# Three of eight token tiles combined on TensorE with diagonal weight matrices

### What does this kernel compute?

```python
def rms_norm(x, g):
    xf = x.astype(jnp.float32)
    y = xf * lax.rsqrt(jnp.mean(xf * xf, axis=-1, keepdims=True) + EPS)
    return (y * g.astype(jnp.float32)).astype(x.dtype)
...
        y = hier_moe(u2, router_coarse_w[l], router_coarse_b[l], router_fine_w[l], router_fine_b[l],
                     moe_w_gate[l], moe_w_up[l], moe_w_down[l])
        h = h + gate2[:, None, :] * y
    return rms_norm(h, norm_f_g)
```

### What does the change do?

TensorE sums tiles 1, 3 and 5 into two PSUM banks each: the identity times `hf`, then, for each of the two expert rows, a diagonal matrix of that tile's weights times the rows. VectorE builds the six diagonal matrices of 128x128 after the last expert tile. ScalarE and VectorE read those three tiles from PSUM. The rows of each tile have a semaphore of their own (in the first four, one that also counted the load of `x`, renamed for that), VectorE's order of combining and finishing is new, and the stores go in the order 0 to 7.

```diff
@@ sizes and names
-        OUT_ORDER = (1, 3, 0, 4, 2, 5, 6, 7)
+        PE_SUM = (1, 3, 5)
+        sum_bank = {1: 4, 3: 6, 5: 0}
...
+        pick_w = ar(12288 + 2 * D + 2 * J * 1024, 2 * len(PE_SUM) * P).rearrange("p (i k m) -> p i k m", k=2, m=P)
+
+        def summed(j):
+            if j in PE_SUM:
+                return ps[:, sum_bank[j]:sum_bank[j] + 2, :].rearrange("p b n -> p (b n)")
+            return hf[:, j, :]
@@ sync
-            load(hf, h_rows, "h_again")
+            load(hf, h_rows, "closing_in")
...
-            load(gf_bc, bcast(a["norm_f_g"], D), "gf_in")
+            load(gf_bc, bcast(a["norm_f_g"], D), "closing_in")
...
             for j in range(J):
                 for k in range(2):
-                    load(ycomb[2 * j + k], y_v[k][:, j, :], f"ycomb_in{j // 2}")
-            for j in OUT_ORDER:
+                    load(ycomb[2 * j + k], y_v[k][:, j, :], f"rows_in{j}")
+            for j in range(J):
@@ tensor, at its end
+            pe.wait_ge(sem("closing_in"), 32)
+            for t in PE_SUM:
+                for half in range(2):
+                    mm(ps[:, sum_bank[t] + half, :], ident[:, :], hf[:, t, HALF * half:HALF * half + HALF], start=True, stop=False)
+            pe.wait_ge(sem("pick_w_done"), 2 * len(PE_SUM))
+            for i, t in enumerate(PE_SUM):
+                pe.wait_ge(sem(f"rows_in{t}"), 48 if t < J // 2 else 32)
+                for k in range(2):
+                    for half in range(2):
+                        last = mm(ps[:, sum_bank[t] + half, :], pick_w[:, i, k, :], ycomb[2 * t + k][:, HALF * half:HALF * half + HALF], start=False, stop=(k == 1))
+                last.then_inc(sem("pe_summed"), 1)
@@ scalar
-                act.wait_ge(sem("combined"), j + 1)
+                if j in PE_SUM:
+                    act.wait_ge(sem("pe_summed"), PE_SUM.index(j) + 1)
+                else:
+                    act.wait_ge(sem("combined"), j - sum(t < j for t in PE_SUM) + 1)
                 if j:
                     act.wait_ge(sem("ssq3_done"), j)
-                fn(gf_tmp, hf[:, j, :], ACT.Square, scale=1.0 / D ** 0.5, accum_out=ssq[:, j:j + 1]).then_inc(sem("ssq3_done"), 1)
+                fn(gf_tmp, summed(j), ACT.Square, scale=1.0 / D ** 0.5, accum_out=ssq[:, j:j + 1]).then_inc(sem("ssq3_done"), 1)
@@ vector
-            dve.wait_ge(sem("gf_in"), 16)
-            dve.wait_ge(sem("h_again"), 16)
+            dve.wait_ge(sem("closing_in"), 32)
+            dve.wait_ge(sem("tiles_done"), inner * 2 + 4)
+            for i, t in enumerate(PE_SUM):
+                for k in range(2):
+                    v.tensor_scalar(pick_w[:, i, k, :], ident[:, :], wsave[:, k, t:t + 1], None, ALU.mult).then_inc(sem("pick_w_done"), 1)
+
             def combine(t):
-                dve.wait_ge(sem(f"ycomb_in{t // 2}"), 64)
-                v.scalar_tensor_tensor(hf[:, t, :], ycomb[2 * t], wsave[:, 0, t:t + 1], hf[:, t, :], ALU.mult, ALU.add).then_inc(sem("first_added"), 1)
-                dve.wait_ge(sem("first_added"), t + 1)
+                dve.wait_ge(sem(f"rows_in{t}"), 48 if t < J // 2 else 32)
+                step(v.scalar_tensor_tensor(hf[:, t, :], ycomb[2 * t], wsave[:, 0, t:t + 1], hf[:, t, :], ALU.mult, ALU.add))
                 v.scalar_tensor_tensor(hf[:, t, :], ycomb[2 * t + 1], wsave[:, 1, t:t + 1], hf[:, t, :], ALU.mult, ALU.add).then_inc(sem("combined"), 1)
             def finish(j):
-                if j not in POOL_OUT:
-                    dve.wait_ge(sem("rstd3_done"), j + 1)
-                    v.scalar_tensor_tensor(hf[:, j, :], hf[:, j, :], rstd[:, j:j + 1], gf_bc, ALU.mult, ALU.mult).then_inc(sem("out_dve"), 1)
-
-            for t in range(J):
-                combine(t)
-                if t >= 2:
-                    finish(t - 2)
-            finish(J - 2)
-            finish(J - 1)
+                dve.wait_ge(sem("rstd3_done"), j + 1)
+                v.scalar_tensor_tensor(hf[:, j, :], summed(j), rstd[:, j:j + 1], gf_bc, ALU.mult, ALU.mult).then_inc(sem("out_dve"), 1)
+
+            combine(0)
+            combine(2)
+            combine(4)
+            finish(1)
+            combine(6)
+            finish(3)
+            combine(7)
+            for j in range(4, J):
+                finish(j)
```

More of the change, by code:

```diff
@@ L294, in _ @@
             for q in range(J // 2):
-                load(h[:, 2 * q:2 * q + 2, :], x_v[:, 2 * q:2 * q + 2, :], f"x_in{q}")
+                load(h[:, 2 * q:2 * q + 2, :], x_v[:, 2 * q:2 * q + 2, :], f"rows_in{q}")
             for k in range(KD):
@@ L536, in inverse_rms @@
                 gp.tensor_tensor(rstd[:, j:j + 1], rstd[:, j:j + 1], half_neg, ALU.pow).then_inc(sem("rstd3_done"), 1)
-            pool.wait_ge(sem("gf_in"), 16)
+            pool.wait_ge(sem("closing_in"), 32)
             for j in range(J):
@@ L853, in _ @@
             for j in range(J):
-                act.wait_ge(sem(f"x_in{j // 2}"), 16)
+                act.wait_ge(sem(f"rows_in{j // 2}"), 16)
                 if j:
```

### What did one profiled run look like?

One profiled execution on the slowest core, in us unless ns is written; L12 is line 12 of the kernel. 1 busy time (PEld: TensorE's weight loads), 2 busy tenths in 40 slices (PEclk: granted clock), 3 DMA queues, 4 the chain that ended last, 5 costly groups with the idle time before them and its releaser, 6 DMA issues.

```text
span 1222.4 us, 23776 instructions
## 1 busy us (share of the span) xinstructions
PE 1028.7 (84%) x9589; PEld 599.5 (49%) x9590; DVE 435.7 (36%) x973; ACT 141.2 (12%) x264; POOL 264.6 (22%) x395
## 2 busy tenths in 40 slices
PE   2699999999999999999954998999999995647930
PEld 0475444445434444454542666666666763324620
DVE  6962324476361211232344222322222221101338
ACT  6302220001110000011120000000000000000003
POOL 1200040050000000000001343444444432213326
PEclk9899999999999999999966999999999998778975
DMA  8700035424430126811186899999999999999845
GB/s 336 269 1 1 1 92 155 129 61 128 129 91 29 43 57 278 314 69 69 69 324 274 336 370 423 423 422 378 422 424 423 422 421 425 425 427 424 355 184 239
DMA packets 81316, 301.42 MB, mean 247 GB/s; under 512 B 13921, under 2 KB 55137, under 8 KB 67181
## 3 DMA queue, kind: packets, MB, share of 16 engines
q1 hardware_dynamic: 71008, 273.42, 56.7%
q0 software_dynamic: 7680, 18.89, 4.0%
q10 hardware_dynamic: 2589, 8.57, 1.7%
HBM read 279.15 MB, written 23.20 MB: 247 GB/s over the span
## 4 chain that ended last, share of the span: by engine, by line
PE 76%; DMA 12%; DVE 5%; issue 3%; POOL 2%; ACT 1%; SPq 1%; POOLq 0%; DVEq 0%; ACTq 0%
PE ps L552 41%; PE ps L787 22%; PE ps L797 10%; DMA arena<-in_moe_w_up_dram 8%; DMA arena<-in_w_mod_dram 2%; DVE pad L1034 1%; SPq L284 1%; PE ps L754 1%; PE ps L637 1%; DMA sg<-u_rows,read_now 1%; PE ps L570 1%; DVE H L1034 1%; DMA arena<-y_rows 1%; POOL small L535 0%; DVE arena L1505 0%
## 5 line engine op out<-in xcount | busy, mean ns | idle before, releaser
L552 PE MATMUL ps<-arena 128*128 128x512 f32 (+3 forms) x1376 | 522.0, 539 | 4.3 <-DMA arena<-in_w_proj_ssm_dram 2.0
L552 PEld LDWEIGHTS ps<-arena 128*128 128x128 f32 x1376 | 252.4, 194 | 263.4 <-issue 254.0
L787 PE MATMUL ps<-arena,gate_bc 128*32 128x256 f32 x4480 | 268.4, 393 | 66.1 <-DMA arena<-in_moe_w_up_dram 38.0
L787 PEld LDWEIGHTS ps<-arena,gate_bc 128*32 128x32 f32 x4480 | 173.8, 113 | 151.4 <-issue 86.1
L1436 DVE STREAM_TRANSPOSE gate_bc<-sg 128x256 f32<-128x256 f32 x80 | 52.2, 653 | 309.0 <-PE ps L787 296.6
L797 PE MATMUL ps<-arena,gate_bc 128*32 128x256 f32 x2240 | 135.3, 379 | 0.0
L797 PEld LDWEIGHTS ps<-arena,gate_bc 128*32 128x32 f32 x2240 | 86.1, 110 | 34.8
L513 POOL DMA_INDIRECT y_rows<-sg,write_now x80 | 81.5, 1019 | 73.6 <-POOL write_now L510 70.0
L505 POOL DMA_INDIRECT sg<-u_rows,read_now x80 | 79.8, 998 | 63.1 <-POOL read_now L502 62.3
L1003 ACT ACTIVATE gate_bc<-ps 128x128 f32<-128x128 f32 x80 | 22.2, 277 | 487.0 <-PE ps L787 487.0
L482 POOL TENSOR_SCALAR small<-small 128x1 f32<-128x1 f32 x8 | 1.5, 190 | 338.6 <-ACT sg L973 338.6
(11 more groups left out here) (237 smaller groups left out, 594.6 us busy)
## 6 DMA issues: line engine op xcount, KB each, us to landing
arena<-in_moe_w_gate_dram SPq DMA_DIRECT2D x24, 2048.0 KB
arena<-in_moe_w_up_dram SPq DMA_DIRECT2D x24, 2048.0 KB
arena<-in_moe_w_down_dram SPq DMA_DIRECT2D x24, 2048.0 KB, 19.0
arena<-in_w_mod_dram SPq DMA_DIRECT2D x32, 512.0 KB, 3.5
H<-in_moe_w_gate_dram SPq DMA_DIRECT2D x8, 2048.0 KB
H<-in_moe_w_up_dram SPq DMA_DIRECT2D x8, 2048.0 KB
pad<-in_moe_w_down_dram SPq DMA_DIRECT2D x8, 2048.0 KB, 28.3
arena<-in_w_mod_dram SPq DMA_DIRECT2D x8, 1024.0 KB, 20.4
```

What stands on the lines that cost most here:

```text
L552: last = mm(out, lhsT, rhs, start=(i == 0), stop=(i == len(pairs) - 1))
L787: last = mm(ps[TS * c:TS * c + TS, 0, 0:2 * P], xT[:, k, :], e_gu[s][:, :, k, P * c:P * c + P], start=(k == 0), stop=(k == KD - 1))
```

### How long did it take before?

| what | value |
|---|---|
| median of 3 runs (lowest, highest) | 1223.02 us (1221.04, 1226.32) |
| profiled execution, its own time | 1224.26 us |
| span of the trace | 1222.4 us |
| busy over the span: PE / DVE / ACT / POOL | 1028.7 / 435.7 / 141.2 / 264.6 us |
| last TensorE matmul ends | 1173.4 us |
| last VectorE instruction ends | 1219.3 us |
| from 1176 us on: DVE combining passes (L1498, L1500), 16 | 10.2 + 10.3 us, mean 1279 and 1285 ns |
| DVE products (L1505), 6 | 11.7 us, mean 1972 ns |
| ACT squares (L1016), 8, each with a read of the sum | 1052 + 186 ns |
| ACT scalings (L1019), 2 | mean 1148 ns |
| POOL inverse roots (L535, L536), 8 | mean 1078 + 1138 ns |
| POOL gain products (L531), 2 | mean 2337 ns |

### What was predicted before the run?

The prediction took VectorE to bound the closing stage: 7.7 us of passes and a 2.5 us earlier start, less waits for rows and GpSimd's chain, save 4.1 to 6.0 us, giving 1218 us, range 1213 to 1223.

### Faster or slower?

The edit hardly moved the run time (-0.35%).

The changed kernel takes 1217.0 us (median of 22 runs, 1212.51 to 1226.39), the kernel before 1222.33 us (22 runs, 1217.09 to 1226.85). The ratio is 0.9965, with a 95% interval of 0.9948 to 0.9982: 2.2 to 6.4 us less. The two medians lie 5.3 us apart, inside that interval.

A forecast was written before the change was run, and what follows sets the result against it.

The forecast's parts named there:

- VectorE sets the end: Closing stage: VectorE hardly rests from 1185.1 us to its last product at 1218.03; six passes fewer take away 7.7 us.
- 2.5 us earlier start: First combining pass: tile 0 starts on its own two loads, 1.05 MB less, an estimated 2.5 us earlier, about 1182.7.
- Waits for rows of tiles 2 and 4, 2.4 us each: VectorE's passes: tiles land every 2.5 us, so VectorE waits about 2.4 us before tile 2 and again before tile 4.
- TensorE's clock: TensorE's three sums: full clock or 0.55, the low one more likely because TensorE idles between its pieces.
- full-clock case: TensorE's sums ready about 1189, 1193.5 and 1199 us, never last; VectorE ends near 1213.3.
- A sum's cost: One tile's four matmuls on TensorE: 3.5 us at full clock, about 7 us at a clock of 0.55.
- The stage's length: Closing stage: VectorE ends near 1213.3 or 1215.2 us, before 1219.3; 4.1 to 6.0 us saved.
- low-clock case: TensorE's sums ready about 1192, 1199 and 1206 us, pushing back squares and inverse roots; VectorE ends near 1215.2.
- Two slow instructions beside GpSimd's products, 2.1 us each: VectorE in the closing stage: two products or passes beside GpSimd's gain products stay slow, 2.1 us each.
- VectorE stands before the product of tile 3: Tile 3's square waits on ScalarE for tile 2's scaling, which waits for GpSimd's gain product; no size given.
- the prediction's way to a slower kernel: Fixed square order makes later tiles wait for half-clock sums, slow passes double: about 1225 us or no gain; slower 0.08.

### Why was the prediction right, and what it had wrong?

The prediction was 1218 us, 5 us less than before; measured were 1217.0 us, 2.2 to 6.4 us less by the interval. The largest chance stood on a change within 0.5%, and that came (0.35%). The main cause of the gain is that TensorE takes six of VectorE's 22 passes and products in the closing stage (from the issue of the first load of expert rows to VectorE's last instruction): that stage went from 41.9 to 35.6 us, with VectorE busy 23.0 us instead of 31.5. With the single-tile waits alone it took 39.3 us, with these and the new order but no sums on TensorE 39.7, with the sums but paired waits 37.4. Those are lengths from one trace each; the timed runs of these three kernels all have 1 in their intervals and don't separate them. VectorE's relief also reached GpSimd: its sixteen small instructions for the inverse roots, most of which stand in the chain that ends last, took 13.1 us instead of 17.7. The second, smaller cause is the start on one tile's rows instead of two: 2.6 us of the stage by itself, 1.8 us beside TensorE's sums.

- **VectorE sets the end.** Close for the kernel before: VectorE was busy 31.5 of the 34.1 us from its first pass to its end, and moving its start by 2.6 us with the single-tile waits moved its end by 2.6 us. That doesn't separate it from the chain over ScalarE and GpSimd, which also begins with its first passes. It no longer holds for the changed kernel, whose chain of waits runs over GpSimd. When tile 5 was given back to VectorE, the stage grew by 3.0 us, but over GpSimd's chain and a first sum that was 1.0 us slower; VectorE waited 1.1 us for GpSimd behind the passes of tiles 5 and 6.
- **2.5 us earlier start.** Measured 2.8 us (first pass 4.93 us after the load's issue, before 7.75).
- **Waits for rows of tiles 2 and 4, 2.4 us each.** Measured 2.54 and 2.51 us. These eat most of what the two gains add up to: 2.8 + 8.5 us come in, 5.1 us of idle time go out.
- **TensorE's clock.** This is the step that failed. It was taken from the 0.55 over the closing stage of a kernel in which TensorE has no work there, and the low clock was called the likelier for all three sums, 7 us each, ready 14.5, 21.5 and 28.5 us after the load's issue. Measured: only the first ran partly at the low level (5.3 us, after 6.4 us of idle time), the clock then rose to 1.00, and the sums were ready 12.9, 16.4 and 21.5 us after the issue; the prediction's full-clock case had 11.5, 16 and 21.5. Here the clock of the idle stage said what the next work started with, not what it went on with. The Trainium skill, page "TensorE: Matmul & The Clock Gate", section "Part 1: The HAM clock gate", says that the unit is throttled by default and activity releases the throttle. The trace agrees: 0.50 in the first 5 us around the sum's start, 0.89 in the next, 1.00 from 1187 to 1192 us; and with seven filler matmuls ahead it stayed at 1.00 until the third sum had begun, and the first sum took 3.67 us.
- **A sum's cost.** It was put at 3.5 us at full clock and measured 3.7. At a clock of 0.55 that figure gives 6.4 us, not the 7 that were written; sums that ran mostly at 0.50 took 6.3 to 6.7 us in three other traces.
- **The stage's length.** The full-clock case gave 1213.3 - 1177.46 = 35.8 us, the low-clock case 37.7; measured 35.6. The forecast of 1218 us lay between the cases, and in the trace the stage ended as in the lower one. That close agreement is partly luck. The terms that were named (7.7 and 2.5 us less, twice 2.4 us more) give an end at 1213.9, not 1213.3, and the wait before the product of tile 3 would come on top; smaller stalls than forecast, the next point, made up for it.
- **Two slow instructions beside GpSimd's products, 2.1 us each.** Over-priced: tile 4's pass lost 2.0 us (3.24 instead of 1.28), but at the second product VectorE's product of tile 3 ran out of PSUM at 1.28 us, and only the pass behind it lost 0.9 us (2.17).
- **VectorE stands before the product of tile 3.** It stood 0.76 us. The prediction did name the chain over GpSimd, but put no price on its growth beside VectorE's work. It was also the chain of the prediction's way to a slower kernel, and it did set the end, with one slow sum in place of three. With GpSimd's two products given to VectorE, which takes ScalarE's two scalings away as well, the stage fell to 32.6 us and the kernel to 0.9942 of before (0.9913 to 0.9971): once VectorE was relieved, that chain and its stalls held 3 us. After that the landing of the rows of tile 6 and VectorE's work behind it set the end.

That this came out as 0.35% and not 0.5% is not explained by the stage: 6.2 us are 0.51%, at the edge of the interval. The runs of each kernel are spread over 10 to 14 us, and single traces differ by up to 8 us before the closing stage begins. The trace of the changed kernel is of one of its fastest executions (1212.91 us), with the fastest first sum of the four that came after more than 6 us of idle time; a slower one, as in the other three, may make its stage longer. Which of the two figures is nearer the truth stays open.

### What carries over to other kernels?

Moving passes from the busiest engine to an idle one pays until the next wait takes over; list the landing times of its inputs and the neighbours' chain at the new pace before you add up the passes. Here 8.5 us less work and a 2.8 us earlier start gave 6.2 us. After such a move, test again whether work once put on a helper engine still helps: here taking GpSimd's two products away gave 3.1 us more in the closing stage of one trace. The share of an engine that is busy does not say that it sets the end: follow the chain of waits in each new kernel.

### What did the runs show of the hardware that was not expected?

**A VectorE operand in PSUM leaves GpSimd alone.** With all tensors in SBUF, VectorE's product (1.28 us) took 3.35 us beside GpSimd's gain product before. In the changed kernel the product of tile 3, with its sum in PSUM and only the gain, of the two 128x1024 inputs, in SBUF, took 1.28 us beside the same GpSimd instruction (1196.37 beside 1196.30, 2.35 us). The small GpSimd instruction took 1.32 us beside an SBUF product and 0.22 us beside a PSUM one. The Trainium skill, page "SBUF — State Buffer", section "Who interferes with whom", says that a VectorE instruction with two SBUF inputs contends with a GpSimd instruction that reads SBUF, and that one with at most one SBUF input (outside the two-port modes) does not. The traces agree in both directions. So a sum left in PSUM relieved VectorE twice: by its passes, and by products that don't collide.

**The price of a cold start varies.** The first sum took 5.3 us in the changed kernel, and about 6.3 to 6.7 us in three other traces in which TensorE had idled 6.4 to 8.2 us, against 3.67 us after 0.35 us of idle time. In the kernel without GpSimd's products, whose first sum was slowest (begun at 1186.82, ScalarE's square of it at 1193.58), the windows show the low clock for longer:

```profile
1187.00:1192.00 5.00, 5.00 (x6) 0.50 1.03 412
1192.00:1197.00 5.00, 5.00 (x12) 0.90 1.03 409
```

It did not keep that kernel from the shortest stage of all.
